# Two-layer attention and retention trunk: order of the first items of a pair, the beginning, the key tokens and the tail

## The diff under test

In each layer, for the first two items of pairs 1 to 3, the half unit now comes ahead of both scores on TensorE, VectorE adds both biases, then does that half unit, and makes the next unit's residue after the scaling; the values of the pair before come ahead of the transposes of the first item's probabilities. The key tokens use a fifth bank, with the sample's tile first. At the beginning the tiles of x are cut 2 + 3 instead of 3 + 2, the sample's columns are loaded in parts, one warming product stands where four stood (and four where two stood, behind the second tile), and the bias lines are made later. In the tail the last block is cut into its later 320 and its earlier 256 tokens, and for the earlier ones x is transposed before and added in the transposed form. The diff is cut to its core.

```diff
+        def opening(k):
+            return ahead(k + 1)
...
-            return 4 + t % 4 if group < 2 else (4, 5, 3, 6, 4)[t]
+            return (4 + t % 4, (4, 5, 6, 7, 1)[t], (4, 5, 3, 6, 4)[t])[group]
+        def tok_order(group):
+            return (QT,) + tuple(range(QT)) if group == 1 else tuple(range(TT))
...
+                if s:
+                    sp.dma_start(stage[0:DEC, QT, c], x_sample[0][:, c]).then_inc(x_rest_in[s - 1], 16)
...
-            eng.dma_start(stage[0:DEC, QT, :], x_sample[0]).then_inc(x_sample_in, 16)
+            eng.dma_start(stage[0:DEC, QT, 0:FIRST_COLS], x_sample[0][:, 0:FIRST_COLS]).then_inc(x_sample_in, 16)
...
-                nc.scalar.activation(x[:, k, CUT:TOK], ps[:, 5 + 2 * (k % 2), 0:TOK - CUT], ACT.Copy).then_inc(x_tail, 1)
+                nc.scalar.activation(x[:, k, HEAD:TOK], ps[:, 5 + 2 * (k % 2), 0:TOK - HEAD], ACT.Copy).then_inc(x_tail, 1)
...
+                    if opening(k):
+                        probs_out(k - 1)
                     if k < NA:
                         exponentials(k)
                     if k == 0:
-                        for t in range(TT):
+                        for t in tok_order(1):
                             tok_copy(l, 1, vr, t)
-                    if 1 <= k <= NA:
+                    if 1 <= k <= NA and not opening(k):
                         probs_out(k - 1)
...
-                dve.wait_ge(x_ps, k + 1)
-                nc.vector.tensor_copy(x[:, k, 0:CUT], ps[:, 4 + 2 * (k % 2), 0:CUT]).then_inc(evacuated, 1)
+                dve.wait_ge(x_head, k + 1)
+                nc.vector.tensor_copy(x[:, k, 0:HEAD], ps[:, 4 + 2 * (k % 2), 0:HEAD]).then_inc(evacuated, 1)
...
-                    if k < NA and not late:
+                    if k < NA and not late and not opening(k) and not ahead(k):
                         add_bias(k)
-                    if k - 1 in AT_A:
+                    if k - 1 in AT_A and not ahead(k):
                         half_unit(PRE + AT_A.index(k - 1))
                     if late:
                         add_bias(k)
+                    if opening(k):
+                        add_bias(k)
+                        add_bias(k + 1)
+                        half_unit(PRE + AT_A.index(k), low=False)
                     if k % IA == 1 and k < NA:
                         decode_queries(k // IA)
                     if k < NA:
                         scale_probs(k)
+                    if opening(k):
+                        unit_lo(FIRST_HALF + (PRE + AT_A.index(k)) // 2 + 1)
...
+                        dve.wait_ge(last_ps, 2)
+                        nc.vector.tensor_tensor(work[:, 1, early], ps[:, 3, 0:2 * P], row_f[:, early], ALU.mult).then_inc(last_x, 1)
+                        cols = slice(P * c, P * c + P)
+                        dve.wait_ge(y_rest_copied, 1)
+                        dve.wait_ge(y_ps, KD + 1)
+                        nc.vector.tensor_tensor(stage[:, 0:2, cols], ps[:, 4, 0:2 * P].rearrange("p (t n) -> p t n", t=2),
+                                                stage[:, 0:2, cols], ALU.add).then_inc(y_last, 1)
...
-            keep_warm(4)
+            keep_warm(1)
...
                 if k == 1:
-                    keep_warm(2)
+                    keep_warm(4)
...
-                    if k < NA and not late and not ahead(k):
+                    if k < NA and not late and not opening(k) and not ahead(k):
                         scores(k)
-                    if ahead(k + 1):
-                        scores(k + 1)
+                    if k == 1:
+                        pe.wait_ge(tok_evac, 3 * TT * l + TT + 1)
                     if k in AT_A:
                         half_unit(PRE + AT_A.index(k))
                     if k < NA and late:
                         scores(k)
+                    if opening(k):
+                        scores(k)
+                        scores(k + 1)
                     if k == 0:
                         pe.wait_ge(qk_normed, 8 * l + 8)
-                        to_tokens(l, 1, qk[:, 4:8, :])
+                        pe.wait_ge(evacuated, U_LAYER * l + FIRST_HALF + (PRE - 1) // 2 + EV + 1)
+                        to_tokens(l, 1, qk[:, 4:8, :], tok_order(1))
                     if k == 1:
                         pe.wait_ge(tok_evac, 3 * TT * l + 2 * TT)
-                    if 1 <= k <= NA:
-                        probs(k - 1)
                     if k > IA and k % IA == 1:
                         for done in range(k - IA - 1, k - 1):
                             values(done)
+                    if 1 <= k <= NA:
+                        probs(k - 1)
...
-                    last_part(0, slice(0, CUT))
+                    last_part(0, late, range(FT))
                     y_tiles(c - 1)
-                    last_part(1, slice(CUT, TOK))
+                    for t in range(2):
+                        last = nc.tensor.transpose(ps[:, 1, tok(t)], x[:, c, tok(t)], ident)
+                    last.then_inc(y_rest_ps, 1)
+                    last_part(1, early, range(5))
...
+                    last_part(1, early, range(5, FT))
                     pe.wait_ge(last_x, 2)
...
+                    for t in range(2):
+                        last = nc.tensor.transpose(ps[:, 4, tok(t)], work[:, 1, tok(t)], ident)
+                    last.then_inc(y_ps, 1)
```

More of the change, by code:

```diff
@@ L295, in build @@
         last_ps, last_x, qk_gains_in = sem("last_ps"), sem("last_x"), sem("qk_gains_in")
-        mix_gains_in, mix_gains_ps, mix_gains_set, rest_set, x_sample_in = (sem(n) for n in (
-            "mix_gains_in", "mix_gains_ps", "mix_gains_set", "rest_set", "x_sample_in"))
+        y_rest_ps, y_rest_copied = sem("y_rest_ps"), sem("y_rest_copied")
+        mix_gains_in, mix_gains_ps, mix_gains_set, rest_set, x_sample_in, x_head = (sem(n) for n in (
+            "mix_gains_in", "mix_gains_ps", "mix_gains_set", "rest_set", "x_sample_in", "x_head"))
+        x_rest_in = [sem(f"x_rest_in{s}") for s in range(1, KD // 2)]
         block = ctx.enter_context(nc.Block())
@@ L323, in wait_apart @@
             eng.sem_inc(passed[eng.engine], 1)
+        FIRST_COLS = 2 * P
         FIRST_OUT = U_IN
@@ L433, in build @@
         CUT = 3 * P
+        HEAD = 2 * P
         LATE = slice(TOK - P, TOK)
@@ L563, in _ @@
             cols = slice(P * KD - P, P * KD)
[L564 to L567, removed]
+            sp.wait_ge(y_copied[0], KD)
+            sp.dma_start(y_tok[:, 2:QT, cols], stage[:, 2:QT, cols]).then_inc(y_out, 16)
+            sp.wait_ge(y_copied[1], KD)
+            sp.dma_start(y_sample[0][:, cols], stage[0:DEC, QT, cols]).then_inc(y_out, 16)
+            sp.wait_ge(y_last, 1)
+            sp.dma_start(y_prompt[0][0:P, cols], stage[:, 0, cols]).then_inc(y_out, 16)
+            sp.wait_ge(y_out, 16 * (2 * KD + 2))
             sp.wait_ge(ka_out, 32 * DEPTH)
@@ L681, in tok_copy @@
             def tok_copy(l, group, dst, t):
-                eng.wait_ge(tok_ps, 3 * TT * l + TT * group + t + 1)
+                eng.wait_ge(tok_ps, 3 * TT * l + TT * group + tok_order(group).index(t) + 1)
                 r = tok_rows(group, t)
@@ L1068, in _ @@
                         cols = slice(P * KD - P, P * KD)
+                        eng.wait_ge(y_rest_ps, 1)
+                        nc.scalar.activation(stage[:, 0:2, cols], ps[:, 1, 0:2 * P].rearrange("p (t n) -> p t n", t=2),
+                                             ACT.Copy).then_inc(y_rest_copied, 1)
                         eng.wait_ge(y_ps, KD)
-                        nc.scalar.activation(stage[:, 0:QT - 1, cols], ps[:, 6, 0:CUT].rearrange("p (t n) -> p t n", t=QT - 1),
+                        nc.scalar.activation(stage[:, 2:QT, cols], ps[:, 6, 0:2 * P].rearrange("p (t n) -> p t n", t=2),
                                              ACT.Copy).then_inc(y_copied[0], 1)
-                        eng.wait_ge(y_ps, KD + 1)
-                        nc.scalar.activation(stage[:, QT - 1, cols], ps[:, 5, 0:P], ACT.Copy).then_inc(y_copied[0], 1)
+                        nc.scalar.activation(stage[0:DEC, QT, cols], ps[0:DEC, 7, 0:P], ACT.Copy).then_inc(y_copied[1], 1)
                         eng.wait_ge(y_last, 1)
-                        eng.dma_start(y_sample[0][:, cols], stage[0:DEC, QT, cols]).then_inc(y_out, 16)
+                        eng.dma_start(y_prompt[0][P:2 * P, cols], stage[:, 1, cols]).then_inc(y_out, 16)
         @block.vector
@@ L1129, in x_copy, with bias_lines @@
             def x_copy(k):
-                dve.wait_ge(x_ps, k + 1)
-                nc.vector.tensor_copy(x[:, k, 0:CUT], ps[:, 4 + 2 * (k % 2), 0:CUT]).then_inc(evacuated, 1)
[L1133 to L1139, removed]
+                dve.wait_ge(x_head, k + 1)
+                nc.vector.tensor_copy(x[:, k, 0:HEAD], ps[:, 4 + 2 * (k % 2), 0:HEAD]).then_inc(evacuated, 1)
+            def bias_lines():
+                dve.wait_ge(rel_in, 16)
+                line = work[0:DEPTH * HA].rearrange("p a b -> p (a b)")
```

(72 more changed lines are left out.)

## The program it belongs to

```python
for l in range(DEPTH):
    qa, ka, va, qr, kr, vr, gr = project(xp, norm_mix[l], w_in[l], q_norm[l], k_norm[l])
    o_a = band_attention_prompt(qa, ka, va, rel_table[l])
    o_r, S_p = retention_prompt(qr, kr, vr)
    xp = merge_and_ffn(xp, o_a, o_r, gr, ret_norm[l], w_out[l], norm_ffn[l], w_gate[l], w_up[l], w_down[l])
    ...
    qa, ka, va, qr, kr, vr, gr = project(xs, norm_mix[l], w_in[l], q_norm[l], k_norm[l])
    o_a = band_attention_sample(qa, ka, va, cache_a_k[l], cache_a_v[l], rel_table[l])
    o_r, S_s = retention_sample(qr, kr, vr, state_ret[l])
    xs = merge_and_ffn(xs, o_a, o_r, gr, ret_norm[l], w_out[l], norm_ffn[l], w_gate[l], w_up[l], w_down[l])
```

## Baseline

| what | value |
|---|---|
| time, median of 3 runs (lowest, highest) | 1417.38 us (1416.13, 1417.68) |
| the profiled execution's own time | 1417.31 us |
| its span | 1415.5 us |
| TensorE busy | 1402.0 us, 99% |
| VectorE busy | 998.9 us, 71% |
| ScalarE busy | 620.9 us, 44% |
| chain that ended last, by engine | TensorE 96%, VectorE 2%, ScalarE 1% |

### One profiled run, no edit

How to read it: one execution, slowest core, us unless ns; L and a number is a source line. 1 busy time by engine, 2 the same in 40 slices (tenths; PEclk the granted TensorE clock), 3 DMA queues, 4 the chain that set the end, 5 groups by cost and what they waited for, 6 DMA issues and landing times.

```text
span 1415.5 us, 29005 instructions
## 1 busy us (share of the span) xinstructions
PE 1402.0 (99%) x10910; PEld 1376.4 (97%) x10910; DVE 998.9 (71%) x1930; ACT 620.9 (44%) x1089; POOL 46.9 (3%) x89
## 2 busy tenths in 40 slices
PE   9999999999999999999999999999999999999999
PEld 8999889999999999999999988999999999999998
DVE  6358855789998359995442786577899963799832
ACT  5324545646554124553222254465465531355421
POOL 2001100100000000000010011001000000000000
PEclk9999999999999999999999999999999999999999
DMA  8223422333333233323253253215233332333332
GB/s 241 85 75 109 130 61 63 125 89 90 90 89 112 82 85 88 95 80 103 70 149 90 60 161 96 59 53 164 70 81 90 89 107 64 102 101 89 99 90 72
DMA packets 226509, 136.21 MB, mean 96 GB/s; under 512 B 4776, under 2 KB 220512, under 8 KB 226416
## 3 DMA queue, kind: packets, MB, share of 16 engines
q1 hardware_dynamic: 220240, 113.82, 28.7%
q0 software_dynamic: 5936, 20.82, 4.6%
q10 hardware_dynamic: 240, 0.32, 0.1%
HBM read 122.04 MB, written 8.18 MB: 92 GB/s over the span
## 4 chain that ended last, share of the span: by engine, by line
PE 96%; DVE 2%; ACT 1%; issue 0%; DVEq 0%; ACTq 0%
PE ps L1797 37%; PE ps L2224 34%; PE ps L1945 14%; PE ps L2002 1%; PE ps L2048 1%; PE ps L2024 1%; DVE sc L1300 1%; PE ps L1847 1%; PE ps L2104 1%; PE ps L2304 1%; PE ps L2131 1%; PE ps L2113 1%; PE ps L1855 0%; PE ps L2133 0%; DVE lo_of L1083 0%
## 5 line engine op out<-in xcount | busy, mean ns | idle before, releaser
L1797 PE MATMUL ps<-act,hi_down 128*128 128x288 f32 x1364 | 271.9, 295 | 0.0
L1797 PE MATMUL ps<-mix,hi_of 128*128 128x288 f32 x1216 | 243.7, 296 | 1.3 <-DVE lo_of L1083 1.2
L1797 PEld LDWEIGHTS ps<-act,hi_down 128*128 128x128 f32 x1364 | 218.5, 188 | 0.0
L1945 PE MATMUL ps<-mix,hi_of 128*128 128x288 f32 x1024 | 210.3, 299 | 0.0
L1797 PE MATMUL ps<-act,lo_down 128*128 128x288 f32 x682 | 201.1, 295 | 0.0
L1797 PEld LDWEIGHTS ps<-mix,hi_of 128*128 128x128 f32 x1216 | 194.5, 188 | 2.2 <-DVE lo_of L1083 1.6
L1797 PE MATMUL ps<-mix,lo_of 128*128 128x288 f32 x608 | 179.2, 295 | 0.0
L1945 PEld LDWEIGHTS ps<-mix,hi_of 128*128 128x128 f32 x1024 | 162.9, 188 | 11.1 <-issue 11.1
L1945 PE MATMUL ps<-mix,lo_of 128*128 128x288 f32 x512 | 150.9, 295 | 0.0
L931 ACT ACTIVATE hi_S<-sum_S 128x512 fp32r<-128x512 f32 x176 | 106.6, 628 | 95.4 <-DVE sum_S L1521 93.8
L2224 PE MATMUL ps<-sums_a,hi_A 128*128 128x288 f32 x704 | 142.7, 296 | 0.5 <-DVE sums_a L1493 0.4
(11 more groups left out here) (280 smaller groups left out, 2686.7 us busy)
## 6 DMA issues: line engine op xcount, KB each, us to landing
raw_of<-in_w_in SPq DMA_DIRECT2D x56, 512.0 KB, 3.8
raw_down<-in_w_down SPq DMA_DIRECT2D x32, 704.0 KB, 4.6
pair_raw<-in_w_gate SPq DMA_DIRECT2D x42, 512.0 KB, 4.0
pair_raw<-in_w_up SPq DMA_DIRECT2D x42, 512.0 KB, 5.2
raw_of<-in_w_out SPq DMA_DIRECT2D x16, 512.0 KB, 4.1
mix<-att POOLq DMA_DIRECT2D x8, 576.0 KB, 5.2
strip_even<-bias_lines POOLq DMA_DIRECT2D x8, 320.0 KB, 6.0
strip_odd<-bias_lines POOLq DMA_DIRECT2D x8, 320.0 KB, 5.3
```

Source lines behind the costliest of these rows:

```text
L1797: last = nc.tensor.matmul(ps[:, bank + half, 0:HALF], weights(w, slot, nk)[:, k, :], tile[:, part, HALF * half:HALF * half + HALF], start= ...
L1945: last = nc.tensor.matmul(ps[:, half_bank(i), 0:HALF], weights(w, n % 2, KD)[:, k, :], mix[:, k, part, HALF * half:HALF * half + HALF], st ...
```

## Forecast, written ahead of the run

TensorE, busy 99% of the span, was taken to bound the kernel; openings 5.6, key tokens 0.7, beginning 1.2 and tail 0.4 us sum to 7.9 us (about 0.56%), giving 1409.6 us, between 1406.8 and 1413.0.

## Measured

The kernel now needs 0.56% less time.

The changed kernel takes 1409.39 us (median of six runs, 1407.75 to 1410.28) where the kernel before, timed beside it, takes 1416.57 us (1416.13 to 1417.68). The ratio is 0.9944 with a 95% interval of 0.9934 to 0.9954: faster by 0.56%.

A forecast was written before the change was run, and what follows sets the result against it.

The forecast's parts named there:

- TensorE bounds the kernel: Whole kernel: TensorE is busy 99% of the span, so only its few gaps, some 13 us, can be had.
- Openings: Pairs 1 to 3, two layers: half unit ahead of first item's scores fills TensorE's 0.94 us bias wait, 5.6 us.
- The values: Openings: moved ahead of the transposes, they cover the softmax, so VectorE's row ends before TensorE needs it; no own size.
- The other side: Openings: VectorE's pile delays next unit's weight residues, TensorE stands 0.9 us longer six times, 1420.5 us; slower given 0.02.
- Key tokens: Key tokens wait 0.37 us for a bank; a fifth bank saves that twice, 0.7 us.
- Beginning: Kernel start: one warming product instead of four and a smaller first sample load bring first projection forward 1.2 us.
- Tail: Kernel end: add behind last product (0.36 us) and 0.16 us idle go, wider operations and transposes cost some; 0.4 us gained.

## Afterwards

### Why the prediction was right, and where a step of it was not

The main cause is the openings of pairs 1 to 3, the first two items of each pair of heads. With them alone put back the kernel took 1414.72 us instead of 1409.39, and the six waits of 0.94 us for the bias stood in the trace again, 5.6 us; in the changed kernel there are none.

- *TensorE bounds the kernel and only its gaps, some 13 us, can be had.* Right. Its busy time went from 1402.0 to 1401.3 us, its idle time from 13.5 to 6.3 us; 7.2 of the 7.9 us of span come from the idle part.
- *Openings: the first item's scores wait 0.94 us for VectorE's bias on the decode scores, at three openings in each of two layers, and the half unit put ahead of them fills the wait, 5.6 us.* Right: a half unit of 3.2 us now stands between the decode scores and the first item's scores, and VectorE's bias ends inside it. Between the same pieces of work the two traces differ by 2.73 and 2.71 us, 5.44 us in both layers.
- *The values, moved ahead of the transposes of the probabilities, cover the softmax.* Right, and it is a condition, not an extra: with the values alone put back behind the transposes the time was 1415.37 us, and TensorE stood six times for the scaled probabilities, 6.0 us in all. Moving the half unit alone only moves the wait from the bias to the scaling.
- *The other side: VectorE's longer row of work at an opening makes the next unit's weight residues late.* Did not come: they were there at 151.14 us and were read from 153.90 us.
- *Key tokens: a fifth bank takes away a wait of 0.37 us in each layer, 0.7 us.* Right in mechanism, as both waits are gone, but too small: 1.1 us, read from the two traces, as no run put the key tokens back alone. The pause of 0.37 us cost more than itself. The last four transposes took 0.60 us behind it; within a row of twenty they take 0.44 us (2.35 us for twenty less 1.91 us for sixteen). 0.37 + 0.16 is 0.53 us a layer. The Trainium skill, page "TensorE: Matmul & The Clock Gate", section "Step-by-step: what each phase is for", says that the drain of one product overlaps the fill of the next and that a single one cannot hide its drain; the 0.16 us agree with it.
- *Beginning: one warming product (its result is not read) ahead of the first tile of x instead of four, and a smaller first load of the sample, bring the first projection forward, 1.2 us.* The size held in the two profiles (1.16 us to the second unit of the projection; 1.66 us by medians side by side), but the step that named the count of warming products as what holds the first projection failed. With the old counts put back alone, four ahead of the first tile and two behind the second instead of one and four, the kernel took 1408.86 us beside 1408.75: the trade is neutral. The products taken from ahead of the first tile stand behind the second tile instead, and in the changed kernel they keep the third tile until 10.82 us, past the weight residues at 10.69 us; before, the first projection waited 1.16 us for those. One product ahead with only two behind was not run. With the whole old beginning put back the time was 1410.41 us, so what gains is among the loads, the cut of the tiles 2 + 3 and the later bias lines; which of them is open. Of the cut the trace shows this much: VectorE copies 256 columns of each tile in 0.42 us instead of 384 in 0.55 us, and with the old counts put back alone the chain that ended last goes through the tiles in steps of 1.13 us instead of the 1.19 us of the kernel before. In the changed kernel that chain goes through the four warming products there and then through TensorE's own steps of 1.33 us a tile.
- *Tail: VectorE's last add behind the last product goes, 0.4 us.* The mechanism held, the size did not: 0.19 us, read from the two traces. From the start of the last block to its last product TensorE takes 9.88 us instead of 9.96 (the products take 8.80 us instead of 9.41 by the more even cut, and five transposes moved in between them take 0.55 us), and from there to the end of the span 3.88 us instead of 3.99. VectorE's add is gone from its old place, but the new last add on transposed data, 0.42 us, replaces a copy of 0.28 us.

The total came out at 1409.39 us against 1409.6 us forecast (the forecast gains of 7.9 us taken from 1417.38 us give 1409.5 us). So close a hit is partly luck: the key tokens gave 0.4 us more, the openings and the tail 0.2 us less each, and in four executions with the new beginning the start of the second unit lay anywhere between 19.58 and 20.96 us, a spread wider than the 1.2 us forecast for the beginning.

### What to carry to other kernels

Where the engine that bounds a kernel waits a fixed time for another engine at the head of a group, put work that is already ready into that place, and then look for the next operation whose input this delays: here the cover had to be laid twice, a half unit over the bias and the values over the softmax, and the first cover without the second was worth nothing. The pause of 0.37 us in a row of small products cost 0.53 us here, so the row of a wait can be less than what the wait costs. A gain of a microsecond at a kernel's start should not be read from one trace of each kernel, since the start itself can differ from execution to execution.

### What the runs showed of the hardware

The moment at which TensorE's products become fast at the start is not set by the program alone. The same four warming products behind the second tile took 3.28, 3.12, 2.64 and 1.89 us in four executions with the same beginning, the first and the third of them the changed kernel itself, and the second unit of the projection then started at 20.96, 20.94, 20.24 and 19.58 us. A record of such a product takes about 0.63 us before that moment and 0.38 us after it; the profile's granted clock reads 1.00 throughout. The Trainium skill, page "TensorE: Matmul & The Clock Gate", section "What's actually happening", says that the number of slow products at a kernel's start differs from run to run of the same kernel; the 3.28 and 2.64 us of the changed kernel agree. With the old beginning (four products ahead of the first tile, the sample loaded whole) these four took 3.78 us in two executions, and with the old counts but the new loads 2.61 and 3.04 us; whether the loads have a part in that was not tried.
